# A decoder block: the attention stages unrolled into 52 units over pairs of heads

## What was changed

Both loops and the blocks around them become one unrolled block. A unit now holds two heads and one block of queries; the four compressed units hold all four blocks. There are 16 units for the dilated attention and 36 for the sparse attention. The probabilities are scaled on VectorE before they are transposed, and the product with the values gives the output already transposed, one head in the upper and one in the lower half of a bank; all three branches are summed in it. The pieces of `w_in` come in a new order, the dilated values are projected to rows straight away, and all later projections are cut into quarters of six matmuls that stand between the units. The compression comes first.

```diff
+        pieces = [("kcr", COL_KCR), ("vcr", COL_VCR), ("q0", COL_QA), ("k0", COL_KA), ("v0", COL_VA), ("v1", COL_VA + P),
...
+        units = []
+        for p_ in range(8):
+            if p_ < 4:
+                units += [dict(pair=p_, qt=qt, br=None) for qt in range(NT)]
+            else:
+                units += [dict(pair=p_, qt=0, br=0)] + [dict(pair=p_, qt=qt, br=br) for qt in range(NT) for br in (1, 2)]
+        NU = len(units)
...
+        products = [("wide", n) for n in range(4)] + [("rows", "v0", 0), ("rows", "v0", 1), ("gates",)] + [("wide", PIECE["q1"]), ("wide", PIECE["k1"])]
+        N_FIRST = len(products)
...
+        parts = [(f, j) for f in range(N_FIRST, NF) for j in range(4)]
+        N_A = first_unit[4]
+        quota = [2.9 * (i + 1) for i in range(N_A)]
+        rest = (len(parts) - 2.9 * N_A) / (NU - N_A - 3)
+        quota += [2.9 * N_A + rest * min(i + 1, NU - N_A - 3) for i in range(NU - N_A)]
...
+                def scores(i):
+                    u = units[i]
+                    keys, name = keys_of(u)
+                    pe.wait_ge(F["evicted"], max(made["q%d" % u["pair"]], made[name]))
+                    if i:
+                        pe.wait_ge(F["biased"], 2 * i)
+                    q = qT[:, u["pair"] % 2]
+                    for t in range(NT) if u["br"] == 0 else (u["qt"],):
+                        for hh in range(2):
+                            rows = slice(64 * hh, 64 * hh + 64)
...
+                                last = nc.tensor.matmul(bank[BS[hh]][:, 0:n_of(u)], q[rows, t * P:(t + 1) * P], keys[rows, 0:n_of(u)], start=True, stop=True)
+                    last.then_inc(F["scored"], 1)
+
+                def turn(i):
+                    u = units[i]
+                    for hh in range(2):
+                        pe.wait_ge(F["scaled"], 2 * i + hh + 1)
+                        if i:
+                            pe.wait_ge(F["copied"], 2 * i - 1 + hh)
...
+                                last = nc.tensor.transpose(bank[BT[hh]][:, j * P:(j + 1) * P], sc[:, i % 3, hh, j * P:(j + 1) * P], ident)
+                        last.then_inc(F["transposed"], 1)
+
+                def values(i):
+                    u = units[i]
+                    p_ = u["pair"]
+                    pe.wait_ge(F["copied"], 2 * i + 2)
...
+                        for j in range(nch):
+                            for hh in range(2):
+                                last = nc.tensor.matmul(bank[BV[p_ % 2]][64 * hh:64 * hh + 64, u["qt"] * P:(u["qt"] + 1) * P], values_of(u, j, hh),
+                                                        pT[:, i % 2, hh, j * P:(j + 1) * P], start=u["br"] is None and j == 0,
+                                                        stop=u["br"] != 1 and j == nch - 1, skip_group_check=True)
+                    last.then_inc(F["values"], 1)
...
+                scores(1)
+                for i in range(NU):
+                    if i + 2 < NU:
+                        scores(i + 2)
+                    now = in_slot[i]
+                    for v in now[:(len(now) + 1) // 2]:
+                        part(*v)
+                    if i == 0:
+                        pe.wait_ge(s_cmp, 2)
+                        pe.wait_ge(s_hg, 4)
+                    turn(i)
+                    for v in now[(len(now) + 1) // 2:]:
+                        part(*v)
+                    if i:
+                        values(i - 1)
+                values(NU - 1)
...
+                    for hh in range(2):
+                        nc.vector.tensor_tensor_reduce(out=sc[:, i % 3, hh, 0:n_of(u)], in0=bank[BS[hh]][:, 0:n_of(u)],
+                                                       in1=bias[:, u["pair"] % 2, hh, S - n_of(u):S], scale=1.0, scalar=0.1 * BIG, op0=ALU.add, op1=ALU.min,
+                                                       accum_out=minus_max[:, i % 4, hh:hh + 1]).then_inc(F["biased"], 1)
+
+                def scale(i):
...
+                    c = coef[:, i % 4, :]
+                    nc.vector.reciprocal(c, rowsum[:, i % 4, :])
+                    dve.drain()
+                    if u["br"]:
+                        nc.vector.tensor_tensor(c, c, g3[:, u["qt"], u["br"], :, u["pair"] - 4], ALU.mult)
+                        dve.drain()
+                    for hh in range(2):
+                        nc.vector.tensor_scalar(sc[:, i % 3, hh, 0:n_of(u)], sc[:, i % 3, hh, 0:n_of(u)], c[:, hh:hh + 1], None, ALU.mult).then_inc(F["scaled"], 1)
...
+                for i in range(NU):
+                    if i + 2 < NU:
+                        add_bias(i + 2)
+                    if i + 1 < NU:
+                        scale(i + 1)
+                    for f, j in in_slot[i]:
+                        if j == 3:
+                            evict(f)
...
+                exps(0)
+                exps(1)
+                for i in range(NU):
+                    if i + 2 < NU:
+                        exps(i + 2)
+                    copies(i)
...
-                for k in range(KD):
-                    for t in range(NT):
-                        last = nc.tensor.transpose(bank[k][:, t * P:(t + 1) * P], y[:, t, k * P:(k + 1) * P], ident)
-                    last.then_inc(M["yt_done"], 1)
-                pe.wait_ge(M["yt_lo"], KD)
```

More of the change, by code:

```diff
@@ new lines, in build @@
+        kcT = small[:, 608:640]
+        hTc = small[:, 188:436].rearrange("p (i c n) -> p i c n", i=2, c=2)
+        rowsum = small[:, 140:148].rearrange("p (b i) -> p b i", b=4)
+        minus_max = small[:, 148:156].rearrange("p (b i) -> p b i", b=4)
+        coef = small[:, 156:164].rearrange("p (b i) -> p b i", b=4)
+        c_max, c_sum, c_coef = (small[:, 188 + 8 * i:196 + 8 * i].rearrange("p (i t) -> p i t", i=2) for i in range(3))
+        qT = work[:, 0:1024].rearrange("p (b n) -> p b n", b=2)
@@ new lines, in build @@
+        gnT = sc[0:24, 0, 0, :]
+        yT = y[:, :, :].rearrange("p a b -> p (a b)").rearrange("p (c n) -> p c n", c=KD)
+        F = {n: sem("f_" + n) for n in "done evicted scored biased exped scaled transposed copied values y_out".split()}
+        s_hid, s_gelu, s_cmp = sem("s_hid"), sem("s_gelu"), sem("s_cmp")
+        s_w1, s_posT = sem("s_w1"), sem("s_posT")
+        s_xagain = sem("s_xagain")
+        s_hg = sem("s_head_gates")
+        s_yhi, s_ylo, s_c = sem("s_y_hi"), sem("s_y_lo"), sem("s_c")
@@ new lines, in build @@
+        BF, BS, BT, BV = (0, 1), (2, 3), (4, 5), (6, 7)
+        units = []
+        for p_ in range(8):
+            if p_ < 4:
+                units += [dict(pair=p_, qt=qt, br=None) for qt in range(NT)]
+            else:
+                units += [dict(pair=p_, qt=0, br=0)] + [dict(pair=p_, qt=qt, br=br) for qt in range(NT) for br in (1, 2)]
+        NU = len(units)
+        last_unit = {p_: max(i for i, u in enumerate(units) if u["pair"] == p_) for p_ in range(8)}
+        first_unit = {p_: min(i for i, u in enumerate(units) if u["pair"] == p_) for p_ in range(8)}
@@ new lines, in build @@
+        products = [("wide", n) for n in range(4)] + [("rows", "v0", 0), ("rows", "v0", 1), ("gates",)] + [("wide", PIECE["q1"]), ("wide", PIECE["k1"])]
+        N_FIRST = len(products)
+        n = PIECE["q2"]
+        while n < WM_PIECE:
+            if pieces[n][0] in ("v2", "vs"):
+                products += [("rows", pieces[n][0], 0), ("rows", pieces[n][0], 1)]
+                n += 2
+            else:
+                products.append(("wide", n))
+                n += 1
+        NF = len(products)
@@ new lines, in build @@
+        made = {}
+        for f, v in enumerate(products):
+            if v[0] == "wide":
+                made[pieces[v[1]][0]] = f + 1
+            elif v[0] == "rows":
+                made[v[1]] = f + 1
+        read_by = {}
+        for f, v in enumerate(products):
+            if v[0] == "wide":
+                read_by[v[1]] = f + 1
+            elif v[0] == "rows":
+                read_by[PIECE[v[1]]] = read_by[PIECE[v[1]] + 1] = f + 1
+        parts = [(f, j) for f in range(N_FIRST, NF) for j in range(4)]
@@ L238, in build, with values_of, blocks_of, n_of @@
+        def values_of(u, j, i):
+            if u["br"] is None:
+                c = (u["pair"] % 2) * P + DH * i
+                return vv[u["pair"] // 2][:, j, c:c + DH]
+            c = (u["br"] - 1) * P + DH * i
+            return vv[0][:, j, c:c + DH]
+        def blocks_of(i, half):
+            return y[:, 2 * i + half, 512:512 + 16 * NC].rearrange("p (t g n) -> p t g n", t=8, g=2)
+        def n_of(u):
+            return P * (u["qt"] + 1)
         with nc.Block() as block:
@@ L246, in _ @@
                         sp.dma_start(cst[:, o:o + NT], a["cst"][:, o:o + NT]).then_inc(s_ident, 16)
[L247 to L255, removed]
+                for n in range(2):
+                    load_columns(sp, n)
                 for i, n in enumerate("kv"):
@@ L301, in _ @@
[L301 to L371, removed]
@@ L710, in _, with compress_blocks @@
```

(137 more changed lines are left out.)

609 lines of the change are left out of this document (230 added, 379 removed).

## The computation

```python
xn = rmsnorm(h, g_mix[i])
proj = xn @ w_in[i]
qa, ka, va, qb, kc_raw, vc_raw, k_slc, v_slc, k_win, v_win, g_nsa, g_a, g_b = jnp.split(proj, offsets, axis=-1)
y_a = dilated_attention(heads(qa, 8), heads(ka, 8), heads(va, 8), slopes_a)      # 8 heads, 3 patterns
kc = compress_blocks(heads(kc_raw, 2), ...)                                       # 31 compressed tokens
vc = compress_blocks(heads(vc_raw, 2), ...)
gates = jax.nn.sigmoid(g_nsa).reshape(B, S, 3, 8)
y_b = nsa_attention(heads(qb, 8), kc, vc, k_slc, v_slc, k_win, v_win, gates, slopes_b)  # 8 heads, 2 kv groups, 3 branches
merged = (jax.nn.sigmoid(g_a) * (y_a @ w_branch_a[i]) + jax.nn.sigmoid(g_b) * (y_b @ w_branch_b[i]))
h = h + merged @ w_out[i]
h = h + moe_ffn(rmsnorm(h, g_ffn[i]), ...)      # 64 experts, 8 of them per token
h = h + (p[i] @ w_ple[i]) * jax.nn.sigmoid(rmsnorm(h, g_ple[i]) @ w_ple_gate[i])
```

## Baseline

| what | us |
| --- | --- |
| time, median of 3 runs (lowest, highest) | 1524.19 (1504.94, 1525.63) |
| the profiled execution, its own time | 1477.22 |
| its span | 1475.4 |
| TensorE busy in the span | 1312.4 (89%) |
| VectorE busy | 475.3 (32%) |
| ScalarE busy | 270.6 (18%) |
| GpSimd busy | 269.7 (18%) |
| gate and up products of the experts (L1384), 2144 instructions of 128x512 in column strips of 32 | 312.4 |
| transposes of the normalised input (L297), then of `y` (L1000), 32 each | 6.7 and 6.7 |

### Its profile

One profiled execution on the slowest core, in us unless ns is written; L12 is line 12 of the kernel. 1 busy time (PEld: TensorE's weight loads), 2 busy tenths in 40 slices (PEclk: granted clock), 3 DMA queues, 4 the chain that ended last, 5 costly groups with the idle time before them and its releaser, 6 DMA issues. The chain is left out here.

```text
span 1475.4 us, 19745 instructions
## 1 busy us (share of the span) xinstructions
PE 1312.4 (89%) x7497; PEld 754.5 (51%) x7498; DVE 475.3 (32%) x1149; ACT 270.6 (18%) x670; POOL 269.7 (18%) x199
## 2 busy tenths in 40 slices
PE   4999999999999798989789999888988899997787
PEld 3677769666666466888434533333333333332333
DVE  6222322343422523733662222112111111111485
ACT  2211120333322124310101111111111111111210
POOL 5343432020100300421001111111111111110000
PEclk8999999996855657999979999999999999999799
DMA  8222510411200200222608989999999999993850
GB/s 251 64 68 60 158 41 1 115 29 28 57 14 0 71 14 2 85 80 77 266 15 360 386 336 422 424 421 417 418 411 407 411 412 412 402 401 147 362 234 31
DMA packets 117063, 306.48 MB, mean 208 GB/s; under 512 B 20576, under 2 KB 79104, under 8 KB 91264
## 3 DMA queue, kind: packets, MB, share of 16 engines
q1 hardware_dynamic: 104752, 271.40, 47.8%
q0 software_dynamic: 12240, 34.09, 5.8%
HBM read 289.73 MB, written 26.21 MB: 214 GB/s over the span
## 5 line engine op out<-in xcount | busy, mean ns | idle before, releaser
L1384 PE MATMUL bank<-sb_gate_up,sb_xgT 128*32 128x512 f32 (+2 forms) x2144 | 312.4, 623 | 44.6 <-DMA sb_gate_up<-in_w_up 43.7
L1384 PEld LDWEIGHTS bank<-sb_gate_up,sb_xgT 128*32 128x32 f32 (+2 forms) x2144 | 100.7, 121 | 225.4 <-issue 221.9
L1408 PE MATMUL bank<-sb_down,sb_work 128*32 128x512 f32 (+2 forms) x1072 | 153.2, 595 | 1.8 <-ACT sb_work L1539 0.6
L203 POOL TENSOR_TENSOR sb_w_hl<-sb_r,sb_w_hl 128x1024 fp32r<-128x1024 f32 x54 | 130.5, 2419 | 100.7 <-ACT sb_w_hl L1141 90.0
L393 PE MATMUL bank<-sb_x_hl,sb_w_hl 128*128 128x512 f32 x384 | 139.8, 493 | 0.0
L1441 POOL DMA_INDIRECT expert_rows<-sb_rows_out,sb_work x42 | 42.6, 1015 | 474.0 <-DVE sb_rows_out L1500 464.0
L1508 DVE TENSOR_TENSOR sb_work<-sb_work,bank 128x256 f32<-128x256 f32 x42 | 17.8, 423 | 335.5 <-ACT sb_work L1533 335.5
L210 PE MATMUL bank<-sb_x_hl,sb_w_hl 128*128 128x512 f32 x480 | 113.4, 397 | 1.4 <-DVE sb_small L526 1.0
L416 DVE CUSTOM_DVE_ANT_0 sb_work<-bank,sb_work 128x128 f32<-128x128 f32 (+3 forms) x128 | 53.3, 416 | 176.2 <-PE bank L364 174.2
L197 POOL CAST sb_w_hl<-sb_r 128x1024 fp32r<-128x1024 f32 x38 | 39.5, 1040 | 369.1 <-PE bank L393 239.0
L210 PEld LDWEIGHTS bank<-sb_x_hl,sb_w_hl 128*128 128x128 f32 x480 | 91.1, 191 | 20.6 <-DVEq L528 1.1
(11 more groups left out here) (253 smaller groups left out, 1358.1 us busy)
## 6 DMA issues: line engine op xcount, KB each, us to landing
sb_gate_up<-in_w_gate SPq DMA_DIRECT2D x64, 1024.0 KB, 17.5
sb_gate_up<-in_w_up SPq DMA_DIRECT2D x64, 1024.0 KB, 21.9
sb_down<-in_w_down SPq DMA_DIRECT2D x64, 1024.0 KB, 20.6
sb_r<-in_w_in SPq DMA_DIRECT2D x34, 512.0 KB, 3.7
sb_rows_even<-expert_rows SPq DMA_DIRECT2D x4, 2048.0 KB, 15.6
sb_rows_odd<-expert_rows SPq DMA_DIRECT2D x4, 2048.0 KB, 18.4
sb_r<-in_w_out SPq DMA_DIRECT2D x8, 512.0 KB, 3.8
sb_w_ple_gate<-in_w_ple_gate SPq DMA_DIRECT2D x1, 4096.0 KB, 22.7
```

Source lines behind the costliest of these rows:

```text
L203: nc.gpsimd.tensor_tensor(w6_hl[:, slot, 1], raw_at[buf], w6_hl[:, slot, 0].bitcast(F32), ALU.subtract).then_inc(s_split, 1)
L1384: last = nc.tensor.matmul(bank[BH][rows, :], xgT[:, k, rows], gate_up[slot_of[r]][:, :, k, :], start=k == 0, stop=k == KD - 1)
L1408: last = nc.tensor.matmul(bank[BO[i]][rows, :], hT[:, c, rows], Wd[slot_of[r]][:, c, i * 512:(i + 1) * 512], start=c == 0, stop=c == 1)
```

## Timing with the edit

Faster: a run takes 13.7% less time than it did.

The changed kernel takes 1279.0 us, the median of 10 runs (1278.09 to 1281.13). The kernel before takes 1485.45 us over its 10 runs (1477.99 to 1525.63). The ratio is 0.8631, with a 95% interval of 0.8618 to 0.8645: faster by 13.7%, and outside the predicted range of 1320 to 1430 us. The three runs known at the time of the prediction were among the longest of the kernel before; its time moves with TensorE's granted clock (in later runs a span of 1475.0 us went with a mean clock of 0.891, one of 1524.8 us with 0.859). The changed kernel's mean clock lies between 0.945 and 0.955.

A forecast was written before the change was run, and what follows sets the result against it. TensorE was taken to bound the kernel up to the merge: 416 us at full clock, less 30, plus about 15, merge near 430 to 440 instead of 586 us, some 145 us sooner; 1379 us, within 1320 to 1430.

The forecast's parts named there:

- transposes and small products: Ahead of the merge: 272 transposes 48 us; head gates, compression products and compressed branch some 35 us.
- The full clock nearly throughout: TensorE was expected at the full clock nearly throughout, where two of three earlier stretches had a mean of 0.60.
- the spread projections: Projections spread between the units were the stated reason to expect the full clock nearly throughout.
- 30 us off for heads on two halves of the array: Scores and values: both heads of a pair side by side overlap, taking 30 us off 133 us.
- The sum of 416 us: TensorE before the merge at full clock: projections 200, scores 68, values 65, transposes 48, the rest some 35 us.
- 15 us for filling the pipeline and stalls on VectorE: Ahead of the merge: about 15 us added for pipeline filling and stalls while VectorE scales probabilities before the transposes.
- the strongest danger: VectorE's scaling stretches 52 units to over 10 us each, TensorE's clock stays low: about 1560 us; slower by over 2%, 0.03.
- The start from 1524.19 us: The whole kernel's time before the change, 1524.19 us, against which the forecast of 1379 us was set.
- The rest keeps its time: What follows the start of the merge was claimed to keep its time.

## Afterwards

### Why the prediction was right in direction and wrong in size

The forecast was 1379 us, a saving of 145 us taken from the then median of 1524.19 us. Measured were 1279.0 us. By the two profiled executions, 1477.22 and 1279.19 us, the saving is 198 us. The main cause is that TensorE gets through the part ahead of the merge in 360.0 instead of 559.3 us: some 93 us because its granted clock there is 0.98 and not 0.82, some 24 us of idle time, and some 82 us because the same products take less time at the same clock.

The forecast lay 100 us too high: 47 us from its starting point and 53 from a saving that was too small. The term that failed most in the sum is the one for the two heads side by side, 30 us where the runs showed 55. Another 12 us are transposes and small products (83 us in the sum, 71 measured) and 6 us the allowance for filling and stalls. Two faults in the products nearly cancel. Some 13 us have no term: the sum leads to a merge at 27 + 416 - 30 + 15 = 428 us, but the forecast took it at 441.

- **The full clock nearly throughout** was forecast and came: 1.00 from 27 to 360 us. Its stated reason, the spread projections, was not what held it in the changed kernel. With the projections of the sparse units gathered in four lumps the kernel took 1282.84 us and kept the clock. With the lumps, the heads' scores apart and the value products in the old form it took 1429.09 us, and the clock was at 0.50 in every stretch without projections. With the lumps and only the value products of the heads apart (the scores mostly side by side) it stayed at 1.00, at 1308.15 us. So the clock is held by the attention work itself being denser, with the two heads of a pair at work in both halves of the array, or else by projections between thin units; it was lost when neither was there. The kernel before shows the same from the other side: four added full-size matmuls in each unfilled unit of its sparse loop kept three of four turns at 1.00 and made it 2.1% faster (interval 1.8 to 2.4%). Whether the scores apart or the old form of the value products, each alone with the lumps, would be enough to lose the clock was not tried, and neither was the pair of them with spread projections. The Trainium skill, in "TensorE: Matmul & The Clock Gate", section "What's actually happening", says that the throttled state is the default and that activity releases it. The trace of the kernel before agrees only in part: from 400 to 460 us TensorE was busy without a break and the clock stayed at 0.50. The same page of the Trainium skill, in "HAM oscillation — how this bites in real kernels", puts the fall down to gaps in which TensorE is idle. The pause of 9.4 us at the head of the last sparse turn agrees; but in the run with all three edits the clock fell from 1.00 to 0.50 with TensorE busy for 19.6 of the 20 us before, and there the measurement decides.
- **30 us off for heads on two halves of the array** was the term with the right mechanism and too small a size. The scores went from an estimated 68 to 38.8 us and the value products from 65 to 38.9: 55 us off, not 30. The scores run two at a time (0.281 instead of 0.564 us at 512 columns); with the heads apart they took 74.8 us and the kernel 1331.36. That is more than the 68 us of the estimate, which took a shorter matmul to cost in proportion to its columns; at 384 columns it took 21.8/48 = 0.454 us and not 0.423. The value products gain for another reason that the forecast did not name: with 64 value columns as weights and 128 probabilities moving they took 47.1 us even with the heads apart, against 60.0 in the old form, and pairing gave only the last 8 us. The old form alone made the kernel 29 us slower (1308.01 us, without the transposes it would need). "TensorEngine Tiling (Array Packing)" in the Trainium skill, section "Theoretical Speedup", allows up to 2x where one dimension is 64 or less: the scores reach 74.8/38.8 = 1.93, the value products 47.1/38.9 = 1.21.
- **The sum of 416 us** had two faults that nearly cancel. The projections were taken as 864 matmuls of 512 columns at 0.231 us, 200 us; they are 768 and 288 of 256 columns, equal to 912, and their group times are 200.5 and 37.5 us, 238 and not 200. And group times were added as if they stood apart: between 27 and 387 us the groups sum to some 382 us, while the engine was busy for 350.9, since a group's last matmul and the next group's first overlap and both count them (in the timeline each starts some 0.07 us or more before the one ahead of it ends). With the same instructions in fewer groups, the projections in four lumps, the sum fell to 366 us and the busy time only to 347.3. The trace of the kernel before had it too: from 60 to 200 us its groups sum to 147.3 us and the engine was busy for 133.1.
- **15 us for filling the pipeline and stalls on VectorE** was too much: all idle time of TensorE between 27 us and the merge is 9.1 us, of which 3.7 us wait for the new scaling on VectorE. The scaling, named as the strongest danger, took 44 us of VectorE's time and held TensorE up by no more than those 3.7.
- **The start from 1524.19 us** cost nearly as much as the saving. The time and the clock of the kernel before move together from run to run (a span of 1475.0 us at 0.891, 1524.8 us at 0.859), and the three known times came out long; the trace used for the sum was of 1477.22 us. Taking 145 us from the high figure moved the forecast up by 1524.19 - 1477.22 = 47 us, the undersized saving by 53. Ten runs of the changed kernel lie within 3 us. That curing the clock cured the spread is likely but not shown: the kernel before with added matmuls had its clock for three turns of four and still one run of four at 1487.99 us.
- **The rest keeps its time** was right within 1.3 us.

### What to carry to other kernels

Read the granted clock beside the busy share. Here TensorE was 97% busy at a mean clock of 0.60 (378 to 480 us), with small matmuls on half of the array's rows or with 64 columns moving, one after the other. Denser small matmuls (two heads on the two halves of the array, the 64-wide operand as weights) paid twice, in their own time and in the clock; large matmuls put between thin ones paid through the clock alone, and a long pause can undo it. When a kernel's runs spread by 3% and the clock moves with them, take the saving from the time of the profiled execution that the sum was read from. Group times of short, interleaved matmuls overlap at their edges; compare their sum with the busy time of the stretch.

### What the runs showed of the hardware that was not expected

- The clock fell to 0.50 while TensorE was busy without a gap longer than half a microsecond, on scores of 64 rows and value products of 64 columns in sequence with transposes between, and came back in the next run of full-size matmuls. The same arithmetic with the scores side by side and the value products 128 wide held 1.00, with more waits in it (18.39 of 20 us busy).
- After a pause of 6.7 us had brought the clock to 0.50, the same sequence of matmuls that had held 1.00 for 193 us ran at 0.50 for the next 46 us, with TensorE busy for 45.8 of them, before the clock came back.
- Adding 128 matmuls made a kernel 2.1% faster (ratio 0.9787, 0.9758 to 0.9815).
- In float32, two score products on the upper and lower 64 rows run very nearly at once (13.5 against 25.8 us for 48 instructions of 512 columns), while two value products on column halves gain 17% (32.8 against 39.4 us for 400).
